# Expert matmuls with high and low token parts side by side in the stationary operand, 64 slots a pass

### Which function is being tuned?

```python
def grouped_moe(x, w_router, b_router, w_gate, w_up, w_down):   # x: 256 tokens x 1024
    ...
    # one of 4 groups of 4 experts is chosen per token, and the top 2 experts in it
    gate_dense = (jax.nn.one_hot(expert_ids, N_EXPERTS, dtype=jnp.float32) * gates[..., None]).sum(1)
    y = jnp.zeros_like(t)
    for e in range(N_EXPERTS):
        h = jax.nn.silu(t @ w_gate[e]) * (t @ w_up[e])          # each weight 1024 x 1024
        y = y + gate_dense[:, e:e + 1].astype(t.dtype) * (h @ w_down[e])
    return y.reshape(b, s, d)
```

### Which lines change?

- An expert has 64 slots a pass. The stationary operand of 128 columns holds the high parts of the 64 slots in its first half and the low parts in its second, so a chunk takes two products (by the low weights and by the high weights), four matmuls. The two halves of the result are added by a matmul with two stacked identities (`fold`), which also transposes gate and up rows to columns; the scatter adds them for the output.
- The order of the chunks is now gate 0, up 0, and then for each expert gate e+1, down e, up e+1.
- Eight raw buffers and eight split buffers serve the expert chunks; splits run seven chunks ahead.
- If any expert holds over 64 tokens, three more passes over all experts follow.
- The first expert chunks are loaded and split earlier, in the output projection and the router part.

```diff
+RING = 8
+AHEAD_X = 7
+CAP = 64
+CHUNKS_X = 24 * 16
+PASSES = 256 // CAP
...
+            def gather(P):
+
+                pe.wait_ge(sel_ready, P + 1)
+                for j in range(4):
+                    if j > 1:
+                        pe.wait_ge(x_got, P * 4 + (j - 1))
...
+            def rows(chunk, slot, x, k, pair):
+
+                pe.wait_ge(split_x, chunk + 1)
+                for i, w in enumerate((wx_lo[slot], wx_hi[slot])):
+                    for b in range(2):
+                        mm = pe.matmul(banks[:, 2 * pair + b, :], x, w[:, b * 512:(b + 1) * 512],
+                                       start=k == 0 and i == 0, stop=k == KT - 1 and i == 1)
+                mm.then_inc(done_x, 1)
...
+            def turn(row, bank):
+
+                for k in range(KT):
+                    mm = pe.matmul(banks[:, bank, k * CAP:(k + 1) * CAP], row[:, k * 128:(k + 1) * 128], fold,
+                                   start=True, stop=True)
+                return mm
...
+            def cycle(E, q, C, P=None, last=False):
+
+                f = 1 - q
+                pe.wait_ge(up_out, E + 1)
+                turn(up_row, 2 * q + 1).then_inc(up_turned, 1)
+                if not last:
+                    if q == 1:
+                        gather(P)
+                        pe.wait_ge(x_got, P * 4 + 4)
+                    gate_chunks(E + 1, f, C)
+                    pe.wait_ge(slot_gate_s, E + 2)
+                pe.wait_ge(hid_lo, E + 1)
+                for n in range(8):
+                    rows(C + (n if last else n + 8), n, hid_x[:, n, :, :].rearrange("p h n -> p (h n)"), n, q)
+                if not last:
+                    turn_gate(E + 1, f)
+                pe.wait_ge(gated_lo, E + 1)
+                if not last:
+                    up_chunks(C + 16, f, range(8))
                 for t in range(2):
                     for src in (out_lo, out_hi):
...
-                            steps = [(lo, wh), (hi, wl), (hi, wh)]
-                            for i, (x, w) in enumerate(steps):
...
+                def ahead_x(C, C8, n):
+
+                    if type(C) is not int or C + n > 0:
+                        act.wait_ge(done_x, C + n)
+                    split_x_hi(n + AHEAD_X, C8)
...
+                        if n == 5 and not last:
+                            gate_copy(E + 1, f, C)
+                        if n == 13:
+                            act.wait_ge(done_x, C + (8 if last else 16))
+                            act.wait_ge(scattered, E + 1)
+                            for b in range(2):
+                                A_(out_hi[:, b * 512:(b + 1) * 512], banks[:, 2 * q + b, :], ACT.Copy,
+                                   scale=slot_gate[:, q:q + 1]).then_inc(gated_hi, 1)
+                        if n == 15 and not last:
+                            silu(E + 1, f)
+                        if n == 21 and not last:
+                            up_copy(E + 1, f, C + 16)
...
-            TS(flag[:, :], flag_f[:, :], 128.5, None, ALU.is_gt).then_inc(flag_ready, 1)
+            TS(flag[:, :], flag_f[:, :], CAP + 0.5, None, ALU.is_gt).then_inc(flag_ready, 1)
...
+    order = [w_gate[0], w_up[0]]
     for e in range(EXPERTS):
+        order += [w_gate[e + 1], w_down[e], w_up[e + 1]] if e + 1 < EXPERTS else [w_down[e]]
```

More of the change, by code:

```diff
@@ L78, in build_program, with sb @@
     with ExitStack() as ctx:
-        def sb(name, shape, dt=F32):
-            return ctx.enter_context(nc.sbuf_tensor(name, shape, dt))
+        place = {}
+        def sb(name, shape, dt=F32, at=None):
+            size = 4
+            for n in shape[1:]:
+                size *= n
+            if at is None:
+                at = place.get("end", SBUF_FIRST)
+                place["end"] = at + (size + 31) // 32 * 32
+            place[name] = at
+            return nc.alloc_sbuf_tensor_at(name, shape, dt, offset=at)
         def sem(name):
@@ L159, in build_program @@
         ROW = D
[L160 to L164, removed]
+        PAIR = 2 * CAP
+        tok_hi, tok_lo = flat(x_hi)[:, 0:2 * ROW], flat(x_lo)[:, 0:2 * ROW]
+        ex = sb("ex", [128, 5904], F32R, at=place["gates"] + 16 * TOK * 4)
@@ L165, in build_program @@
+        slot_x = ex[:, 0:2 * ROW].rearrange("p (k e h n) -> p k e h n", k=KT, e=2, h=2)
+        hid_x = ex[:, 2048:3072].rearrange("p (k h n) -> p k h n", k=KT, h=2)
+        out_hi, out_lo = ex[:, 3072:4096], ex[:, 4096:5120]
+        sel = [ex[:, 5120 + PAIR * t:5120 + PAIR * (t + 1)] for t in range(2)]
+        sel_t = [ex[:, 5376 + 128 * t:5376 + 128 * (t + 1)] for t in range(2)]
+        slot_row = ex[0:EXPERTS, 5632:5632 + SEQ]
+        pick = ex[0:EXPERTS, 5888:5904]
         cmp = flat(head_sq)[:, 0:256].rearrange("p (t c m) -> p t c m", t=2, c=2)
@@ L175, in build_program @@
-        raw_x = [raw[:, i, :, :].rearrange("p k m -> p (k m)") for i in range(SLOTS)]
-        raw_x += [flat(h)[:, i * ROW:(i + 1) * ROW] for i in range(RAW - SLOTS)]
-        silu_row, hid_row = probs[:, 0:ROW], probs[:, ROW:2 * ROW]
+        lane = flat(head_y)[:, 0:PASSES + SEQ + CAP]
+        fold = flat(head_y)[:, PASSES + SEQ:PASSES + SEQ + CAP]
+        zone = sb("zone", [128, 2 * ROW], at=place["rope_t"])
+        gain_rows = sb("gain_rows", [128, 2 * ROW], at=place["rope_t"] + 8 * ROW)
@@ new lines, in build_program @@
+        raw_x = [zone[:, i * ROW:(i + 1) * ROW] for i in range(2)]
+        raw_x += [raw[:, i, :, :].rearrange("p k m -> p (k m)") for i in range(SLOTS)]
+        raw_x += [flat(h)[:, i * ROW:(i + 1) * ROW] for i in range(2)]
+        wx_hi, wx_lo = [[flat(f)[:, i * ROW:(i + 1) * ROW] for i in range(4)]
+                        + [w[:, i, :, :].rearrange("p k m -> p (k m)") for i in range(SLOTS)]
+                        for f, w in ((f_hi, w_hi), (f_lo, w_lo))]
+        gate_row, up_row = probs[:, 0:ROW], probs[:, ROW:2 * ROW]
@@ L184, in build_program @@
         landed = [sem(f"landed{i}") for i in range(SLOTS)]
-        landed_x = [sem(f"landed_x{i}") for i in range(RAW)]
+        landed_x = [sem(f"landed_x{i}") for i in range(RING)]
+        hi_x = sem("hi_x")
+        split_x = sem("split_x")
+        done_x = sem("done_x")
         hi_ready = sem("hi_ready")
@@ L371, in _ @@
                     load_chunk(g + 1, s)
[L373 to L383, removed]
+            sp.wait_ge(a_lo, LAYERS * 2 * PAIRS + 2)
+            for i in range(2):
+                sp.dma_start(raw_x[i], weights[FIRST_X + i]).then_inc(landed_x[i], 16)
+            for i in range(SLOTS):
+                sp.wait_ge(split_ready, FIRST_X + i + 1)
+                sp.dma_start(raw_x[2 + i], weights[FIRST_X + 2 + i]).then_inc(landed_x[2 + i], 16)
+            sp.wait_ge(tok_turned, 1)
+            for i in range(6, RING):
+                sp.dma_start(raw_x[i], weights[FIRST_X + i]).then_inc(landed_x[i], 16)
             def stream(p):
[L386 to L389, removed]
+                with sp.Fori(0, CHUNKS_X // RING - 1) as g:
+                    for i in range(RING):
+                        sp.wait_ge(split_x, p * CHUNKS_X + g * RING + (i + 1))
+                        sp.dma_start(raw_x[i], weights[bass.ds(g * RING + (FIRST_X + RING + i), 1)]
                                      .rearrange("a p m -> p (a m)")).then_inc(landed_x[i], 16)
@@ L396, in _ @@
             with sp.If(crowded > 0):
-                stream(1)
+                with sp.Fori(0, PASSES - 1) as r:
+                    for i in range(RING):
+                        sp.wait_ge(split_x, r * CHUNKS_X + CHUNKS_X)
+                        sp.dma_start(raw_x[i], weights[FIRST_X + i]).then_inc(landed_x[i], 16)
+                    stream(r + 1)
             for t in range(2):
@@ L737, in _ @@
                                start=True, stop=False, skip_group_check=True)
[L739 to L748, removed]
@@ L750, in scatter @@
-            def scatter():
+            def gather(P):
[3 more added lines that the diff above has]
+                        pe.wait_ge(x_got, P * 4 + (j - 1))
+                    src = (tok_hi, tok_lo)[j // 2]
+                    for i in range(KT // 2):
+                        k = i + KT // 2 * (j % 2)
+                        for t in range(2):
+                            mm = pe.matmul(banks[:, j % 2, i * PAIR:(i + 1) * PAIR],
+                                           src[:, t * ROW + k * 128:t * ROW + (k + 1) * 128], sel[t],
+                                           start=t == 0, stop=t == 1)
+                    mm.then_inc(gathered, 1)
@@ new lines, in turn, with gate_chunks @@
+            def turn(row, bank):
[3 more added lines that the diff above has]
+                return mm
+            def gate_chunks(E, q, C):
+                for n in range(8):
+                    rows(C + n, n, slots_of(n, q), n, q)
+                    if n == 4:
+                        if type(E) is not int or E > 0:
+                            pe.wait_ge(hid_done, E)
+                        for half in range(2):
```

(193 more changed lines are left out.)

131 lines of the change are left out of this document (27 added, 104 removed).

### What does the profiler show before the change?

How to read it: one execution, slowest core, us unless ns; L and a number is a source line. 1 busy time by engine, 2 the same in 40 slices (tenths; PEclk the granted TensorE clock), 3 DMA queues, 4 the chain that set the end, 5 groups by cost and what they waited for, 6 DMA issues and landing times.

```text
span 2049.3 us, 34416 instructions
## 1 busy us (share of the span) xinstructions
PE 1857.2 (91%) x11100; PEld 1600.2 (78%) x11100; DVE 1328.1 (65%) x2023; ACT 1121.3 (55%) x1614; POOL 4.3 (0%) x10
## 2 busy tenths in 40 slices
PE   6999888999979999879997977869999999999996
PEld 5988657999979886679997965747777777777774
DVE  3355557767644565578676444548778788787785
ACT  5644444434356444444343454247777777777774
POOL 0000000000000000000000000000000000000000
PEclk9999889999989998899999987879999999999997
DMA  6532213354525222144554420229888888888884
GB/s 228 174 108 92 83 45 130 132 178 167 179 85 180 96 94 72 62 142 154 174 181 147 166 80 0 75 102 341 283 309 320 309 308 299 307 324 284 306 318 164
DMA packets 101462, 368.72 MB, mean 180 GB/s; under 512 B 11728, under 2 KB 11856, under 8 KB 101152
## 3 DMA queue, kind: packets, MB, share of 16 engines
q1 hardware_dynamic: 100624, 365.27, 50.5%
q0 software_dynamic: 784, 2.77, 0.4%
HBM read 366.93 MB, written 1.06 MB: 180 GB/s over the span
## 4 chain that ended last, share of the span: by engine, by line
PE 71%; DVE 8%; issue 6%; ACT 6%; DMA 6%; DVEq 3%; ACTq 0%; SPq 0%
PE banks L434 15%; PE banks L438 14%; PE banks L436 14%; PE banks L781 13%; DMA h<-in_weights 3%; DMA raw<-in_weights 2%; DVE w_lo L1580 2%; PE banks L745 2%; ACT w_hi L1111 2%; PE banks L516 1%; PE banks L523 1%; PE banks L591 1%; PE banks L459 1%; PE banks L581 1%; PE banks L755 1%
## 5 line engine op out<-in xcount | busy, mean ns | idle before, releaser
L1152 DVE TENSOR_TENSOR w_lo<-raw,w_hi 128x1024 fp32r<-128x1024 f32 x299 | 365.0, 1223 | 235.2 <-ACT w_hi L850 227.0
L434 PE MATMUL banks<-x_hi,w_lo 128*128 128x272 f32 (+1 forms) x1632 | 481.0, 295 | 27.3 <-DVE x_lo L1166 11.5
L438 PE MATMUL banks<-x_hi,w_hi 128*128 128x272 f32 (+1 forms) x1632 | 473.8, 290 | 0.0
L436 PE MATMUL banks<-x_lo,w_hi 128*128 128x272 f32 (+1 forms) x1632 | 471.9, 289 | 0.0
L850 ACT ACTIVATE w_hi<-raw 128x1024 fp32r<-128x1024 f32 x299 | 314.8, 1055 | 139.7 <-PE banks L438 130.5
L1580 DVE TENSOR_TENSOR w_lo<-raw,w_hi 128x1024 fp32r<-128x1024 f32 x256 | 306.2, 1223 | 89.1 <-ACT w_hi L1111 80.7
L434 PEld LDWEIGHTS banks<-x_hi,w_lo 128*128 128x128 f32 x1632 | 310.9, 191 | 42.3 <-issue 33.8
L436 PEld LDWEIGHTS banks<-x_lo,w_hi 128*128 128x128 f32 x1632 | 311.3, 191 | 0.3
L438 PEld LDWEIGHTS banks<-x_hi,w_hi 128*128 128x128 f32 x1632 | 311.2, 191 | 0.0
L1111 ACT ACTIVATE w_hi<-raw 128x1024 fp32r<-128x1024 f32 x256 | 268.0, 1059 | 69.3 <-PE banks L781 57.0
L434 PE MATMUL banks<-f_hi,w_lo 128*128 128x272 f32 x704 | 214.3, 304 | 7.7 <-DVE head_y L1336 5.0
(11 more groups left out here) (296 smaller groups left out, 2351.0 us busy)
## 6 DMA issues: line engine op xcount, KB each, us to landing
raw<-in_weights SPq DMA_DIRECT2D x556, 512.0 KB, 3.4
h<-in_weights SPq DMA_DIRECT2D x130, 512.0 KB, 5.3
h<-in_h_in SPq DMA_DIRECT2D x1, 1088.0 KB, 5.0
rope_t<-in_rope SPq DMA_DIRECT2D x1, 1088.0 KB, 10.5
probs<-bias_dram POOLq DMA_DIRECT2D x1, 1024.0 KB, 8.7
gates<-in_ln_rows POOLq DMA_DIRECT2D x2, 512.0 KB, 4.8
y_out<-wide SPq DMA_DIRECT2D x2, 512.0 KB, 2.7
sq<-in_squares SPq DMA_DIRECT2D x1, 640.0 KB
```

The lines of the kernel that those rows point to most:

```text
L434: pe.matmul(lin[bank][:, 0:n], w_lo[:, s, lhs_k + i, :], hi[:, k, 0:n], start=first and i == 0, stop=False)
L436: pe.matmul(lin[bank][:, 0:n], w_hi[:, s, lhs_k + i, :], lo[:, k, 0:n], start=False, stop=False)
L438: mm = pe.matmul(lin[bank][:, 0:n], w_hi[:, s, lhs_k + i, :], hi[:, k, 0:n], start=False, stop=last and i == steps - 1)
L1152: TT(w_lo[:, s, :, :], raw[:, s, :, :], w_hi[:, s, :, :], ALU.subtract).then_inc(split_ready, 1)
```

### How fast was the old version?

| what | value |
|---|---|
| device time, median of 3 runs | 2046.6 us (2045.72 to 2049.76) |
| profiled execution, span of the core | 2049.3 us |
| mean granted clock of TensorE, share of full | 0.943 |
| PE busy | 1857.2 us, 91% |
| DVE busy | 1328.1 us, 65% |
| ACT busy | 1121.3 us, 55% |
| DMA read from HBM | 366.93 MB, 180 GB/s over the span |

### What did the forecast say?

PE was taken to set the pace before; after, DVE, the stream and ACT, within 2 us of each other, give 37 us an expert. The stage loses 62 us: 2046.6 - 62, about 1985 us, range 1953 to 2025.

### What happened to the run time?

Run time went down by 3.0%.

The kernel after takes 1986.4 us (median of 4 runs, 1984.13 to 1990.29); beside it the kernel before took 2048.2 us (4 runs, 2045.72 to 2053.93). The ratio is 0.9696, 95% interval 0.9677 to 0.9715: 62 us less.

What follows compares the result with a forecast made beforehand.

Steps and rivals of the forecast that it cites:

- the sum: Whole kernel: 2046.6 us less 62 us from the expert stage, about 1985 us.
- PE's six matmuls a chunk: Expert stage before: six 512-column matmuls cost 1.38 us of a chunk's 1.70 us, so PE sets the pace.
- the eight buffers and the lead of seven: Expert stream after: they cover the 5.83 us of a transfer better than six and three; no gain given.
- an expert would take 37 us: Expert stage after: 37 us an expert, 592 us for the stage, 62 us less.
- DVE (33.5 us an expert): Expert stage after: splits of 1.223 us, 29.4 us an expert, plus gated residue, hidden products and selections.
- the stream (34.3): Weight transfers: 323 GB/s at share 0.88 means 367 GB/s if never idle, so 34.3 us an expert.
- ACT (32): Expert stage after: 1.059 us a chunk, 25.4 us an expert, plus row copies, silu and other copies.
- PE at 29: Expert stage after: matmuls 22 us an expert instead of 33, plus smaller gather, sixteen turns and scatter.
- the three would not overlap perfectly: Expert stage after: three resources within 2 us; PE still waits for up copy, gather copies and gated rows.
- the earlier start: Before the expert stage: worth a few us, which extra splits in the router part take back.
- over 64 tokens for one expert: Slower case: three more passes over all weights, about 590 us each, time near 3760 us; slower in all 0.10.
- PE's clock might fall: Smaller danger: PE, now waiting at many chunks, gets a lower granted clock, partly covered by the range's upper end.

### Why was the prediction right, and where its steps were not?

The main cause of the measured gain is the third product that a chunk no longer takes: with a third product put back into the kernel after (the one by the high weights done twice), everything else kept, the kernel took 2074.5 us instead of 1986.4 (+88 us) and PE was busy 96 of 100 us again. It is necessary but not enough. The kernel before with one product left out took 2018.9 us, which is about half of the 62 us. What withheld the other half there were transfers through six raw buffers: with half of their bytes the same kernel took 1971.4 us. In the kernel after it is the lead that matters: with splits three chunks ahead of PE instead of seven, and the eight raw buffers kept, it took 2018.7 us and gave 27 to 32 us back, though its splits hardly waited for transfers.

- **That the time would fall by 62 us to 1985 us.** It fell to 1986.4 us. That the sum came out to 1.4 us is partly luck: the stage gave less, the start and the end gave more, and the two profiled executions, in which the parts were measured, lie 67 us apart where the medians lie 62.
- **That PE's six matmuls a chunk set the pace before.** Right in direction: with six matmuls both arrangements keep PE 95 to 97% busy. But PE was not alone. Once it was relieved, transfers through six raw buffers held the old arrangement: halving their bytes in the two-product kernel took it from 2018.9 to 1971.4 us. The forecast named the eight buffers and the lead of seven as a help and gave them no size; the lead alone carries 27 to 32 us in the kernel after.
- **That an expert would take 37 us instead of 40.8.** It took 37.4 us (74.87 us for two). Before, the whole stage was 660.0 us, 41.2 an expert; after, 602.8 us, 37.7. The stage lost 57.2 us, not 62.
- **That DVE (33.5 us an expert), the stream (34.3) and ACT (32) would bound the stage together, with PE at 29.** This step failed in one part: the stream is no bound. With half the bytes the kernel took 1984.6 us, within 2 us of 1986.4. The 34.3 us came from dividing 323 GB/s by its share of 0.88; with half of DVE's residue left out the stream ran at 384 GB/s over 100 us. DVE is on the path, as argued: computing only half the columns of its splits, 12.7 us of work an expert less, took 63 us off, 3.9 us an expert, with PE then 94% busy and the DMA share at 0.97 to 0.99. In size DVE was busy 31.0 us, ACT 28.8 and PE 32.8 us an expert: DVE was put 2.5 us and ACT 3 us too high, and PE 4 us too low. Of these 4 us some 2.3 are the lower clock, as below.
- **That the three would not overlap perfectly and PE would wait for the up copy, the gather copies and the gated rows.** Right for two of the three. PE waited 17.2 us in 200 for the gated rows, about 3.4 us each time, and 2.3 us for the gather copies; the up copy is not among its waits. The gated rows are an expert's output scaled by its gates, and the next expert's up product needs their banks. The kernel before shows no wait of PE for them in the same stretch: eight gate chunks of the next expert lay between the down product and this wait, where the new order leaves only a turn, the matmuls that transpose the gate row, 1.89 us. In one case of the kernel after, ACT had its part ready at 1517.75 us; DVE's part stood behind splits and began at 1519.49; PE went on at 1521.06. How much of the time this wait costs was not isolated by a run of its own.
- **That the earlier start would be eaten up by extra splits in the router part.** Not borne out: the first matmul of an expert chunk came 6.7 us earlier (1362.6 for 1369.3 us), and the end after the last scatter was 3.1 us shorter. These 9.8 us make up for the 5 us by which the stage fell short, and more, in the profiled runs.
- **That over 64 tokens for one expert would add three passes, and that PE's clock might fall.** The first did not happen: the pair of raw buffers that lies in `zone` took 96 weight transfers and so did the pair in `h`; each pair is a quarter of the eight buffers, so this is 384 chunks, one pass. The clock fell, to 0.93 over the stage from 0.99. After one wait for the gated residue, in which PE stood idle for 3.44 us, it stood at 0.81 over the next 9.18 us, in which 32 matmuls ran that take 32 x 0.229 = 7.3 us at full clock, so 1.9 us more; after the next such wait of 3.43 us the same 32 matmuls took 10.17 us at 0.72, 2.8 us more. That is 2 to 3 us of PE time an expert, on the path only where PE is. The Trainium skill, TensorE: Matmul & The Clock Gate, What's actually happening, says that the default state is throttled and that activity releases it; this trace agrees, with consecutive pairs of 512-column matmuls 0.85 us apart right after the wait (the 1.2 GHz level) and 0.46 us apart further on in the same 9.18 us (2.4 GHz).

Still open: what the new order of gate, down and up is worth by itself, as it was changed in no run alone, and with it the price of the wait for the gated rows; what eight raw buffers are worth against six with the lead kept; and whether ACT's splits are on the path as DVE's are, as DVE waited 33.1 us in 200 for them and no run made them lighter.

### What carries over to other kernels?

Removing work from a full engine yields only what the next limits let through, and a test of the removal alone in the old arrangement gave half of it here: plan the deeper buffers together with it. Whether a stream binds is not read from its busy share: halving the bytes changed nothing at a share of 0.91 and 0.94 in the kernel with eight buffers and a lead of seven, and was worth 47 us at a share of 0.89 and 0.90 in the one with six and three. In engines that work in order, look where a hand-off that another engine waits for stands behind work for later; here PE idled over 3 us for a residue of 1.4 us that was queued behind two splits. The old order kept eight chunks of independent work between that hand-off and the wait for it, and its trace shows no such wait; whether moving them back would pay here was not tried.

### What did the runs show of the hardware?

- The stream of 512 KB transfers on one core reached 410 GB/s in long stretches when DVE freed its buffers faster. The DMA engines' view from 1500 to 1600 us of the kernel with half of the residue, in 40 slices of 2.5 us:

```profile
DMA  9999999999999999999999888979999999999999
GB/s 275 298 392 421 419 413 410 411 406 411 410 410 411 408 410 410 410 410 410 408 413 410 295 334 280 311 288 303 360 406 421 418 411 406 411 411 393 357 388 377
```

  Slices at share 9 carry anything from 275 to 421 GB/s, so a rate divided by its share gave no ceiling: that gave 367 in the forecast. The Trainium skill, HBM Reference, Specifications (TRN2), has a core that streams alone at about 425 GB/s; these slices come close.

- At full clock, 512-column matmuls on fp32r operands follow each other every 0.229 us (2.75 us for twelve), though each is listed with 390 ns. The listed mean is no price for one.
